# Two projections and the first convolution moved in among the preceding tiles of a hybrid encoder step

### Which function is being tuned?

```python
z = rmsnorm(x, p['norm_mix']) @ p['w_in']
za, zg, zq, zk, zv, zc = jnp.split(z, SPLITS, axis=-1)
a = za * jax.nn.sigmoid(zg)                       # 256 channels: two tiles of 128
a, conv_new = causal_dwconv(a, conv_past, ...)    # 31 taps
o_a = jax.nn.silu(layernorm(a, ...))
q = rmsnorm(zq, q_norm); k = rmsnorm(zk, k_norm); v = zv
o_b, ... = banded_window_attention(q, k, v, ...)  # chunks of 64, 3 chunks of keys
# S5: complex diagonal state, u = zc
bu = b_bar * u;  h[t] = a_bar * h[t-1] + bu[t]
y = Re(C h) + d * u;  o_c = gelu(y) * sigmoid(gelu(y) @ w_glu + b)
x += concat(groupwise rmsnorm(o_a | o_b | o_c)) @ w_out
x += (silu(dwconv3(h @ w_gate)) * (h @ w_up)) @ w_down,   h = rmsnorm(x)
```

### What does the change do?

Units g0 and a0 come first in the order of the projections, and PE multiplies them behind the eleventh preceding tile instead of behind the last. For this, DVE scales the core's own frames two blocks at a time, with preceding tiles 6 to 9. DVE multiplies g0 and a0 together behind its part of the twelfth tile and computes nine taps of the first convolution with the last tiles; eleven more stand ahead of `r_sums`, four behind `first_state`, four behind the first scan, and the last three in the first attention step. The r stage stands behind c0 instead of c1. The S5 input products stand behind k and g1 instead of a0 and q0. In the attention steps, the second scan and the turn behind it come one step earlier and the low part of a weight unit two steps later. `lo(4)` to `lo(11)`, which are dropped, do nothing for units below 12. The host lays out the weights in the new order.

```diff
-Z_UNITS = ("c0", "c1", "k", "g0", "g1", "a0", "q0", "q1", "q2", "q3", "v", "a1")
+Z_UNITS = ("g0", "a0", "c0", "c1", "k", "g1", "q0", "q1", "q2", "q3", "v", "a1")
+AMONG, AFTER_TILE = 2, 10
...
# slot_order
         o.append(("pre", j))
+        if j == AFTER_TILE:
+            o += [("z", u) for u in range(AMONG)]
...
     for u, name in enumerate(Z_UNITS):
-        o.append(("z", u))
-        if name == "c1":
+        if u >= AMONG:
+            o.append(("z", u))
+        if name == "c0":
             o += [("r", p) for p in range(PAIRS)]
...
-BU_AFTER = {"a0": range(4), "q0": range(4, 8)}
+BU_AFTER = {"k": range(4), "g1": range(4, 8)}
...
# ScalarE, in the loop over the tiles
+            if j == AFTER_TILE + 2:
+                z_out(0)
...
-        for u in range(NZ):
+        for u in range(AMONG, NZ):
...
-            if u == Z["c1"]:
+            if u == Z["c0"]:
                 for p in range(PAIRS):
                     sums_out(p)
...
# DVE
-            if j >= 6:
-                own_normed(j - 6)
-
+            if 6 <= j < 10:
+                own_normed(2 * j - 12)
+                own_normed(2 * j - 11)
+            if j == 11:
+                gated(0)
+                conv(0, 3)
+            elif j == 12:
+                conv(3, 6)
+
+        conv(6, 9)
         dve.wait_ge(s_prs, 1)
...
         tile_powers()
         dve.wait_ge(s_us, 1 + ACT_TILES)
-        lo(4)
+        conv(9, 20)
         r_sums(0)
-        lo(5)
         r_sums(1)
         first_state()
-        lo(6)
-
-        gated(0)
-        lo(7)
-        conv(0, 8)
-        lo(8)
+        conv(20, 24)
         s5_turned_back(0)
-        conv(8, 10)
-        lo(9)
         s5_scan(0, 0)
-        lo(10)
         s5_scan(0, 1)
         s5_turned_on(0)
-        lo(11)
-        conv(10, 16)
+        s5_last(0)
+        conv(24, 28)
         head_inverse()
-        s5_last(0)
-        conv(16, 19)
         gated(1)
...
# DVE, the attention steps
             if i == 0:
                 s5_turned_back(1)
             elif i == 1:
-                lo(13)
-            elif i == 2:
                 for part in range(2):
                     s5_scan(1, part)
+            elif i == 2:
+                s5_turned_on(1)
             elif i == 3:
-                s5_turned_on(1)
+                lo(13)
...
-            if i < 4:
-                conv(19 + 3 * i, 22 + 3 * i)
+            if i == 0:
+                conv(28, CONV_W)
...
# PE
+            if j == AFTER_TILE:
+                for u in range(AMONG):
+                    z(u)
...
-        for u in range(NZ):
+        for u in range(AMONG, NZ):
             z(u)
-            if u == Z["c1"]:
+            if u == Z["c0"]:
                 for p in range(PAIRS):
                     earlier_states(p)
```

More of the change, by code:

```diff
@@ L1791, in lay_out @@
     va, vg, vq, vk, vv, vc = (w_in[:, cut[i]:cut[i + 1]] for i in range(6))
-    w_z = units(np.concatenate([vc, vk, vg, va[:, :P], head_rows(vq.T).T, vv, va[:, P:]], axis=1))
+    w_z = units(np.concatenate([vg[:, :P], va[:, :P], vc, vk, vg[:, P:], head_rows(vq.T).T, vv, va[:, P:]], axis=1))
     wo = a["w_out"][0]
```

### What does the profiler show before the change?

The page is one execution under the profiler, slowest core; times in us unless marked ns, Lnnn a source line. Parts: engine busy times, 40 slices in busy tenths (PEclk is TensorE's granted clock), DMA queues, the critical chain, the costliest instruction groups (busy, mean ns, idle before and its releaser), DMA issues.

```text
span 485.2 us, 7157 instructions; the slowest of 8 cores (478.4 to 485.2 us)
## 1 busy us (share of the span) xinstructions
PE 439.9 (91%) x2722; PEld 370.9 (76%) x2722; DVE 340.9 (70%) x620; ACT 223.4 (46%) x433; POOL 69.0 (14%) x91
## 2 busy tenths in 40 slices
PE   2999899999997958779969878999999999999997
PEld 1778787665655534435759868999999999999997
DVE  3964785684999899952256877978888888843530
ACT  3583244323127624254374455655566665633320
POOL 3899600000021130000001330000000000000000
PEclk9999999999899977959558989999999999999999
DMA  8954932132125000000003465555555555565640
GB/s 211 315 121 105 313 119 91 43 130 87 44 86 188 12 1 0 0 1 3 0 1 107 155 238 174 189 180 175 174 176 187 186 184 170 154 187 172 188 122 23
DMA packets 20475, 60.83 MB, mean 125 GB/s; under 512 B 3240, under 2 KB 6088, under 8 KB 20312
## 3 DMA queue, kind: packets, MB, share of 16 engines
q1 hardware_dynamic: 20440, 60.36, 39.4%
HBM read 58.42 MB, written 1.98 MB: 124 GB/s over the span
## 4 chain that ended last, share of the span: by engine, by line
PE 63%; DVE 20%; DMA 8%; ACT 3%; issue 3%; SPq 3%; DVEq 0%; ACTq 0%
PE bank L234 14%; PE bank L236 14%; PE bank L235 14%; PE bank L1456 7%; DMA pre_raw<-in_x_pre 5%; PE bank L1513 4%; DVE s_v L1229 3%; DVE s_t L958 3%; DMA bias_by_distance<-rel 3%; PE bank L1620 2%; DVE sig L997 2%; DVE x_gain L1394 1%; DVE minus L1056 1%; PE bank L1579 1%; PE bank L1569 1%
## 5 line engine op out<-in xcount | busy, mean ns | idle before, releaser
L1513 PE MATMUL bank<-w_c,pre_raw 128*128 128x256 f32 x224 | 54.2, 398 | 10.7 <-DVE w_c L972 9.5
L1456 PE MATMUL bank<-x_own,w_raw 128*128 128x320 f32 (+3 forms) x192 | 60.7, 474 | 0.0
L1513 PEld LDWEIGHTS bank<-w_c,pre_raw 128*128 128x128 f32 x224 | 43.9, 200 | 18.3 <-issue 12.4
L234 PE MATMUL bank<-xf_hi,w_hi 128*128 128x264 f32 (+1 forms) x184 | 53.6, 291 | 3.6 <-DVE xf_lo L1379 3.1
L236 PE MATMUL bank<-xf_hi,w_lo 128*128 128x264 f32 (+1 forms) x192 | 55.2, 288 | 0.0
L235 PE MATMUL bank<-xf_lo,w_hi 128*128 128x264 f32 (+1 forms) x184 | 52.9, 288 | 0.0
L1456 PEld LDWEIGHTS bank<-x_own,w_raw 128*128 128x128 f32 x192 | 36.7, 195 | 20.8 <-issue 8.1
L234 PE MATMUL bank<-xf_hi,w_hi_more 128*128 128x262 f32 (+1 forms) x168 | 47.8, 284 | 1.4 <-DVE w_lo L966 1.4
L235 PE MATMUL bank<-xf_lo,w_hi_more 128*128 128x262 f32 (+1 forms) x168 | 47.7, 284 | 0.0
L236 PE MATMUL bank<-xf_hi,w_lo_more 128*128 128x264 f32 (+1 forms) x160 | 45.5, 284 | 0.0
L580 POOL TENSOR_TENSOR w_lo<-w_raw,w_hi 128x1024 fp32r<-128x1024 f32 x7 | 17.5, 2494 | 174.9 <-ACT w_hi L673 174.9
(11 more groups left out here) (285 smaller groups left out, 1105.0 us busy)
## 6 DMA issues: line engine op xcount, KB each, us to landing
w_raw<-in_w_gu SPq DMA_DIRECT2D x24, 512.0 KB, 3.4
w_raw_more<-in_w_gu SPq DMA_DIRECT2D x20, 512.0 KB, 3.3
pre_raw<-in_x_pre SPq DMA_DIRECT2D x14, 512.0 KB, 11.2
w_raw<-in_w_z SPq DMA_DIRECT2D x12, 512.0 KB, 3.4
w_raw<-in_w_o SPq DMA_DIRECT2D x8, 512.0 KB, 3.3
w_raw_more<-in_w_dn SPq DMA_DIRECT2D x8, 512.0 KB, 3.7
w_raw<-in_w_dn SPq DMA_DIRECT2D x8, 512.0 KB, 3.8
x_own<-in_x_own SPq DMA_DIRECT2D x4, 480.0 KB, 13.4
```

What stands on the lines that cost most here:

```text
L234: pe.matmul(out, s_hi, m_hi, start=first, stop=False)
L1456: ins = pe.matmul(b[:, 0:n], raw[raw_slot(u)][:, c], x_own[:, k, at:at + n], start=(k == 0), stop=(k == KD - 1))
L1513: pe.matmul(b[:, 0:D_CONV], pre_raw[j % PRE_RAW][:, k, :], wc[:, k, :], start=(k == 0), stop=(k == KD - 1))
```

### How fast was the old version?

| | |
|---|---|
| median of the runs | 487.09 us (486.67 to 511.6) |
| profiled execution: its own time, its span | 486.97 us, 485.2 us |
| PE busy | 439.9 us, 91% |
| DVE busy | 340.9 us, 70% |
| ScalarE (ACT) busy | 223.4 us, 46% |
| GpSimd (POOL) busy | 69.0 us, 14% |
| PE busy, 75 to 100 us | 25.00 of 25 us, granted clock 1.00 |
| DVE busy, 100 to 120 us | 12.66 of 20 us |
| DVE busy, 120 to 144 us | 22.86 of 24 us |
| PE busy, 156 to 180 us | 17.71 of 24 us, granted clock 0.86 |
| PE busy, 207 to 220 us | 10.58 of 13 us, granted clock 0.50 |
| PE busy, 300 to 485 us | 182.52 of 185 us |
| chain that ended last | PE 63%, DVE 20%, DMA 8%, ACT 3% |

### What was predicted before the run?

The end was taken to follow from when PE finishes the last projection, a1, and what DVE has left behind it. Head rows +8 us, taps given back -5 us, sum +3 us: 489.5 us, range 482 to 496.

### Faster or slower?

New time over old: 1.032, so slower.

| | before | changed |
|---|---|---|
| median of the runs | 487.85 us (6 runs, 486.67 to 511.6) | 509.83 us (6 runs, 502.55 to 518.25) |
| ratio | | 1.032, 95% interval 1.0267 to 1.0374 |
| profiled execution | 486.97 us | 515.56 us |

The account below looks back on a forecast made before the run.

Parts of the forecast that it names:

- The first state late: DVE before the state sums: tile powers end near 92.5 us, eleven taps take 6.4 us, first state near 118 us, before 107.9.
- A pause of PE of some 10 us at the fourth product: PE fills three banks by about 108 us, then stands still some 10 us, as ScalarE waits for the first state.
- Its last projection: End of a1 on PE: from 151.1 us to about 162, possibly more from a part at half clock behind the pause.
- The turn back: Turn of the states back, after the projections: starts near 126 us instead of 121.
- The taps: Attention steps, where DVE is busy 26.65 of 27 us: nine taps fewer there give back 5 us.
- forecast 8: Head rows, hanging on a1 and no longer on the late DVE: their end moves later by about 8 us.
- The sum of +3 us: Whole kernel: +8 us from the later head rows, less 5 us given back in the attention steps.
- the 1.3 us table load: At the end of the tiles: a table load adding 1.3 us to when the tile powers end, near 92.5 us.
- half a microsecond to one: Ahead of the r stage: a loss of half a microsecond to one that may occur.
- The named risk: ScalarE reaches products unwaiting, first state near 108 us, DVE turns back 6 us earlier: about 477 us; over 2% faster, 0.05.

Follow-up runs that it names:

- both pauses gone: Changed kernel with a one-column Sqrt behind the read-out of g0 and the S5 input products behind q0 and q1; 511.36 us on another chip.
- the last three experiments: Changed kernel plus early Sqrt, 509.38 us; kernel before plus Sigmoid at the thirteenth tile, 513.63 us; changed kernel plus early Sqrt, products behind q0 and q1, 511.36 us.

### Why was the prediction wrong?

The prediction forecast 489.5 us (482 to 496) and no difference; the changed kernel took 509.83 us and 503.08 us on two occasions. It described the schedule rightly, to within some microseconds, and had no term for the clock level that set the time.

**Main cause.** Most of the loss is a lower TensorE clock, 0.81 of full speed, on pairs of cores, from 92 us for some 160 us, through the rest of the projections and the attention steps. In all 12 executions of the changed kernel at least one pair has a mean clock that shows it (31 of 48 pairs; one pair of 56, and one core of a second, for the kernel before in two sets of runs beside its variants, while two of its six executions beside the first set of the changed kernel, 498.54 and 511.6 us, were slow as well). Cores with one such stretch have a median span of 499 us, those of the same kernel without it 487 us, the kernel before 483 us. The slowest core, which is the time, is always one of the former. So about 4 us of the loss is schedule and 12 us clock, and more where the feed-forward part lies at 0.81 too (510 to 516 us).

**What brings the low clock.** Shown not to be the cause: the 9 us pause (without it 9 of 16 pairs still had the low clock, 499.39 us; with a 10 us pause put into the kernel before no pair of 16 did), the r stage behind c0, and the taps ahead of the state sums (moved back, singly or together, 48 of 64 pairs still had it, 501 to 503 us). What remains belongs to the work among the tiles; what in it brings the clock down stays open. The leading candidate is a pause of PE of 1.2 us behind a table load: the sigmoid of g0 put the Sqrt table out, the reload of 1.28 us delayed the read-out of the turned powers, and PE stood still in the middle of dense work. Where both cores of a pair did so at once, 15 of 17 pairs fell, 3.9 to 6.5 us behind their restart; where they did not, none of 7. One of the 17 was down already, since 32.3 us, and that fall too came 5.1 us behind pauses which both cores had at once. Against it stands that shared pauses of up to 1.1 us near 60 us, in nine pairs of the same profiles, brought no fall, and that the pause alone, put into the kernel before, gave low pairs in one execution of six. With the table loaded earlier by one small Sqrt, and all else of the change kept, four of four pairs on cores 0 to 3 stayed at full clock near 92 us in two profiles; but that was on another chip, where the low stretches are short and the changed kernel was not run beside it. How a pause shared by two cores would bring the clock down was not tried.

The Trainium skill, page "TensorE: Matmul & The Clock Gate", Part 1, describes a peak-current limit that takes a whole die to 13/16 of the clock. The level agrees: 13/16 is 0.8125 and the windows show 0.81. Its extent does not: here the two cores of a pair fell together while the other pair of the die stayed at 1.00, in the same profile.

**The steps that held.**
- The first state late, because of a later end of the tiles, a table load and eleven taps: forecast about 118 us, measured 120.3 us on core 5, a core at full clock, and 118.9 us in the mean of the six such cores of that profile (107.0 us before, mean of eight).
- A pause of PE of some 10 us at the fourth product: 8.9 us. Its last projection at about 162 us: 165.0 us on that core, with g1 partly at half clock behind the pause (6.36 instead of 4.47 us). The turn back, forecast near 126 us, began at 131.0 us, 5 us later than forecast, since the last products stand behind that g1.
- The taps: forecast 5 us given back in the attention steps. On the six cores at full clock the steps began 10.0 us later than before (173.1 against 163.1 us, means; forecast 8), and the output projection began 5.6 us later (256.0 against 250.4 us). So 4.4 us came back between them, though on core 5 DVE, freed of the taps, waited 4.0 us for PE's scores.
- The sum of +3 us: the cores that kept their clock were 4 us behind (487 against 483 us). Moving the products behind q0 and q1, which takes the long pause away, brought such cores to 482.8 us, and with both pauses gone they were level with the kernel before (484.1 against 484.8 us, cores 0 to 3 of another chip). The mechanism of the stall was right. The sum itself gives 490.1 us from 487.09 us; 489.5 us was forecast.

**The step that failed.** It is the passage from the schedule to the kernel's time. The prediction took the 1.3 us table load into account, but only as delay for DVE, and allowed "half a microsecond to one" ahead of the r stage at its own length. It kept PE's clock as before in dense stretches, and gave no term and no rival to a lower one. The missing term was 12 us, and the range (496 us at the top) was too narrow without it. No core of the profile before is at 0.81 of full clock at any time; the only sign at hand was the slowest of its runs, 511.6 us.

**The named risk** was the other side, 477 us if the first state came at 108 us. It did not come so early. Even with both pauses gone the spans of cores 0 to 3 were only 0.7 us shorter than before; the tiles end some 10 us later there (turns of the powers from 84.1 us against 73.9 us, means), and the first state is there at 117.0 us.

### What carries over to other kernels?

Read a time on eight cores together with each core's clock before explaining it: two variants here took 500 us, one with all cores late at 0.92, one with most cores at 0.89 and others at 485 us, and only the second had the 0.81 level as its cause. When an activation with another table is moved up into a stretch that ends in a Sqrt, look at what waits behind the reload; a small instruction of the later function in idle time takes the load off the path (here it took away the pause of 1.2 us; what that is worth in kernel time was not measured on the same chip). And when work is put in front of a chain whose result another engine waits for (here the first state), look at where that engine's next work on the result stands in its fixed order, and move it back too: here that was worth 4.6 us.

### What did the runs show of the hardware?

- TensorE had three levels of clock in these runs: 1.00, 0.50 behind pauses, and 0.81 with PE fully busy. The 0.81 level came to both cores of a pair at 91.6 and 91.8 us, and ended at 250.8 and 251.0 us, each by its own time; in every profile with this level the two cores of a pair fall about 0.2 us apart. In between it gives way to 0.50 behind pauses and is there again afterwards (core 3: a pause of 5.3 us before 118.5 us, 0.81 again from 124 us).
- Once begun, the low stretch lasted 156 to 162 us in all kernels but those of the last three experiments, whatever the work was, as far as stretches at 0.50 let its end be seen: from near 92 to near 251 us in 15 pairs, from 316.2 to 474.7 us in the feed-forward part, and from 32.3 to 192.2 us in the pair that fell early. On the chip of those three cores 0 to 3 had stretches of 3 to 14 us.
- At 0.81 a projection of 352 columns took 6.07 us instead of 5.00, a ratio of 0.82 in rate. The feed-forward passes lose less: 1,115 instead of 1,235 pieces in 150 us, a ratio of 0.90.
- One chip held cores 4 to 7 at 0.83 to 0.87 for nearly every execution, also of the kernel before (513.84 against 488 us elsewhere), while its cores 0 to 3 had a median span of 484.8 us with the kernel before (483 us elsewhere).
